# Two state copies and six stores take other places in GpSimd's DMA queue, beside a projection and the loads of cached keys

### Which function is being tuned?

```python
# two layers; each: x <- LN(a*x + 0.5*SwiGLU_1(x)); x <- LN(a*x + Mix(x)); x <- LN(a*x + 0.5*SwiGLU_2(x))
def _project(h, w_in, pos):
    B, T = h.shape[:2]
    q, kvc, kvs, kvw, gt, uv, p = jnp.split(h @ w_in, SPLITS, axis=-1)
    q = _rope(q.reshape(B, T, N_HEADS, HEAD_DIM), pos).reshape(B, T, N_KV_HEADS, GROUP, HEAD_DIM)

    def kv(t):
        t = t.reshape(B, T, 2, N_KV_HEADS, HEAD_DIM)
        return _rope(t[:, :, 0], pos), t[:, :, 1]
...
def _mixer_sample(h, pool_c, pool_s, win_buf, pool_buf, page_table, P):
...
    def full(pool_kv, k_new, v_new):
        past = pool_kv[page_table].reshape(B, -1, 2, N_KV_HEADS, HEAD_DIM)
        k = _pad_seq(jnp.concatenate([past[:, :, 0], k_new], axis=1), SLC_BLOCK)
        v = _pad_seq(jnp.concatenate([past[:, :, 1], v_new], axis=1), SLC_BLOCK)
        return k, v
...
    o_c, o_s = _cmp_slc_attend(q, pos, *keys)
    kwb = jnp.concatenate([win_buf[:, :, 0], kw_], axis=1)
    vwb = jnp.concatenate([win_buf[:, :, 1], vw_], axis=1)
...
    z_ext = jnp.concatenate([pool_buf, p], axis=1)
...
    new = (jnp.stack([kc_, vc_], 2), jnp.stack([ks_, vs_], 2),
           jnp.stack([kwb[:, T:], vwb[:, T:]], 2), z_ext[:, T:], gv)
    return y, new
```

### What was edited?

The copy of the window's 508 old rows (`o_win_s`, 4064 KB for all 8 sequences, from DRAM to DRAM) and that of 11 rows of history (`o_pool_s`, 88 KB) are issued right after GpSimd has built the sample's operand `x_both`, during the first chunk of the projection. The six stores of keys and values wait for the last rotation and for four chunks instead of six, and are issued before the first group of keys. The four groups of keys follow one another in GpSimd's program, and the two stores of the pooling rows come behind them.

```diff
--- before.py
+++ after.py
@@ -498,6 +498,10 @@
                 for a in range(2):
                     last = nc.gpsimd.tensor_copy(both[:, :, a, :], xs[:, a, :, TP:T].bitcast(F32))
                 last.then_inc(both_ready, 1)
+                lw = lambda t, n: t[ds(l, 1)].rearrange(n)
+                ops, ows = lw(o_pool_s, "o b s n -> (o b) s n"), lw(o_win_s, "o b s n -> (o b) s n")
+                pool.dma_start(ops[:, 0:11, :], lw(hist_rows, "o b s n -> (o b) s n")[:, 4:15, :]).then_inc(stored, 16)
+                pool.dma_start(ows[:, 0:508, :], lw(win_rows, "o b s n -> (o b) s n")[:, 4:512, :]).then_inc(stored, 16)
                 for c in range(2, NCH):
                     if c % 2:
                         low_wo(at(l, NWR, c + 1), 1)
@@ -507,20 +511,11 @@
                         sl = slice(n * 4 * CW, (n + 1) * 4 * CW)
                         last = nc.gpsimd.tensor_tensor(wo_lo[:, 0, sl], WO[:, 0, sl], wp_hi[n][:, :].bitcast(F32), ALU.subtract)
                     last.then_inc(wo_split, 1)
-                load_groups(l, B, slc_k, 0)
-                pool.wait_ge(pj_freed, at(l, NPJ, NPJ + NT))
+                pool.wait_ge(rope_ready, at(l, NRP, NRP))
                 own(pool)
-                pool.wait_ge(sp_freed, at(l, NCH, NCH + 1))
+                pool.wait_ge(pj_freed, at(l, NPJ, NT * 4 + NT))
                 own(pool)
-                lw = lambda t, n: t[ds(l, 1)].rearrange(n)
-                pool.dma_start(lw(o_pool_p, "o s n -> (o s) n"), pj[P - 15:P, NT - 1, C_P:C_P + 256]).then_inc(stored, 16)
-                ops = lw(o_pool_s, "o b s n -> (o b) s n")
-                pool.dma_start(ops[:, 0:11, :], lw(hist_rows, "o b s n -> (o b) s n")[:, 4:15, :]).then_inc(stored, 16)
-                pool.dma_start(lw(o_pool_s, "o b s n -> (o b) s n")[:, 11:15, :],
-                               pj[0:NS, NT, C_P:C_P + 256]).then_inc(stored, 16)
-                ows = lw(o_win_s, "o b s n -> (o b) s n")
-                pool.dma_start(ows[:, 0:508, :], lw(win_rows, "o b s n -> (o b) s n")[:, 4:512, :]).then_inc(stored, 16)
-                pool.wait_ge(rope_ready, at(l, NRP, NRP))
+                pool.wait_ge(sp_freed, at(l, NCH, 4 + 1))
                 own(pool)
                 for i, (op, os) in enumerate(((o_cmp_p, o_cmp_s), (o_slc_p, o_slc_s), (o_win_p, None))):
                     c0 = C_KV + 256 * i
@@ -530,7 +525,15 @@
                         pool.dma_start(lw(os, "o s n -> (o s) n"), pj[0:NS, NT, c0:c0 + 256]).then_inc(stored, 16)
                     else:
                         pool.dma_start(ows[:, 508:512, :], pj[0:NS, NT, c0:c0 + 256]).then_inc(stored, 16)
+                load_groups(l, B, slc_k, 0)
                 load_groups(l, B, slc_k, 1)
+                pool.wait_ge(pj_freed, at(l, NPJ, NPJ + NT))
+                own(pool)
+                pool.wait_ge(sp_freed, at(l, NCH, NCH + 1))
+                own(pool)
+                pool.dma_start(lw(o_pool_p, "o s n -> (o s) n"), pj[P - 15:P, NT - 1, C_P:C_P + 256]).then_inc(stored, 16)
+                pool.dma_start(lw(o_pool_s, "o b s n -> (o b) s n")[:, 11:15, :],
+                               pj[0:NS, NT, C_P:C_P + 256]).then_inc(stored, 16)
                 pool.wait_ge(gv_ready, at(l, 1, 1))
                 own(pool)
                 pool.dma_start(lw(o_gv, "o s n -> (o s) n"), pj[0:NS, NT, C_V:C_V + 256]).then_inc(stored, 16)
```

### What did one profiled run look like?

How to read it: one execution, slowest core, us unless ns; L and a number is a source line. 1 busy time by engine, 2 the same in 40 slices (tenths; PEclk the granted TensorE clock), 3 DMA queues, 4 the chain that set the end, 5 groups by cost and what they waited for, 6 DMA issues and landing times.

```text
span 2634.5 us, 46437 instructions
## 1 busy us (share of the span) xinstructions
PE 2482.3 (94%) x17836; PEld 2259.9 (86%) x17836; DVE 1044.8 (40%) x1868; ACT 707.2 (27%) x1117; POOL 327.9 (12%) x326
## 2 busy tenths in 40 slices
PE   8999999989788899999999999999997888999997
PEld 8999888888445899999999998887984567999997
DVE  3222111466665732232442221215656657222514
ACT  3222000232454332232332210003214544222312
POOL 0000000021534100002100000000315331000030
PEclk9999999999898999999999999999997989999999
DMA  4322433210553212222223223331116421222222
GB/s 161 124 91 84 134 114 107 98 66 23 186 163 97 81 65 96 80 108 88 93 76 127 87 88 123 133 125 57 67 40 203 151 91 65 81 96 80 92 88 78
DMA packets 110041, 263.88 MB, mean 100 GB/s; under 512 B 15379, under 2 KB 85170, under 8 KB 91314
## 3 DMA queue, kind: packets, MB, share of 16 engines
q1 hardware_dynamic: 99810, 231.12, 25.5%
q0 software_dynamic: 10080, 30.73, 3.5%
HBM read 256.06 MB, written 14.24 MB: 103 GB/s over the span
## 4 chain that ended last, share of the span: by engine, by line
PE 67%; issue 16%; DVE 7%; ACT 2%; SPq 2%; DVEq 2%; PEld 1%; POOL 1%; DMA 1%; PEldq 0%; ACTq 0%; POOLq 0%
PE PS L554 66%; PEld PS L554 1%; DVEq L1699 1%; DVE Z L1702 1%; DVE H L1702 1%; SPq L373 1%; PE PS L1092 1%; DVE xs L1702 1%; SPq L359 1%; ACT WO L1292 1%; DMA WI<-wi_dram 1%; DVE x L1854 1%; DVE xs L1844 1%; DVE sm L2226 0%; POOL wo_lo L467 0%
## 5 line engine op out<-in xcount | busy, mean ns | idle before, releaser
L554 PE MATMUL PS<-xs,wi_hi 128*128 128x272 f32 x5888 | 1113.7, 289 | 4.2 <-DVE wi_lo L1702 2.5
L554 PEld LDWEIGHTS PS<-xs,wi_hi 128*128 128x128 f32 x5888 | 927.8, 189 | 6.5 <-issue 5.7
L554 PE MATMUL PS<-xs,wi_lo 128*128 128x272 f32 x2944 | 854.3, 290 | 0.0
L554 PEld LDWEIGHTS PS<-xs,wi_lo 128*128 128x128 f32 x2944 | 559.3, 190 | 0.0
L1702 DVE TENSOR_TENSOR wi_lo<-WI,wi_hi 128x2048 fp32r<-128x2048 f32 x80 | 183.4, 2292 | 402.5 <-ACT wi_hi L1292 402.5
L554 PE MATMUL PS<-H,WO 128*128 128x272 f32 x1408 | 327.5, 394 | 1.5
L554 PEld LDWEIGHTS PS<-H,WO 128*128 128x128 f32 x1408 | 266.1, 190 | 60.9 <-issue 7.0
L1292 ACT ACTIVATE wi_hi<-WI 128x2048 fp32r<-128x2048 f32 x88 | 168.6, 1916 | 332.4 <-DMA WI<-wi_dram 332.4
L554 PE MATMUL PS<-h_hi,wo_hi 128*128 128x272 f32 x704 | 202.6, 288 | 0.6 <-POOL wo_lo L467 0.6
L554 PE MATMUL PS<-h_hi,wo_lo 128*128 128x272 f32 x704 | 202.7, 288 | 0.0
L554 PE MATMUL PS<-h_lo,wo_hi 128*128 128x272 f32 x704 | 201.7, 287 | 0.0
(11 more groups left out here) (226 smaller groups left out, 2921.9 us busy)
## 6 DMA issues: line engine op xcount, KB each, us to landing
WI<-wi_dram SPq DMA_DIRECT2D x94, 1024.0 KB, 4.7
WO<-wo_dram SPq DMA_DIRECT2D x42, 1408.0 KB, 6.0
M<-cmp_t_dram SPq DMA_DIRECT2D x256, 128.0 KB, 2.2
M<-slc_k_dram SPq DMA_DIRECT2D x128, 64.0 KB, 2.2
M<-slc_k_dram POOLq DMA_DIRECT2D x128, 64.0 KB, 2.5
M<-slc_v_dram SPq DMA_DIRECT2D x128, 64.0 KB, 2.2
M<-slc_v_dram POOLq DMA_DIRECT2D x128, 64.0 KB, 2.4
o_win_s_dram<-win_rows_dram POOLq DMA_DIRECT2D x2, 4064.0 KB, 3.8
```

Of the source, the lines that this page charges most:

```text
L554: return nc.tensor.matmul(out, lhsT, rhs, start=start, stop=stop, skip_group_check=True)
```

### What were the times without the change?

| | us |
|---|---|
| time, median of 3 runs | 2641.12 (2640.87 to 2641.47) |
| profiled execution, its own time | 2636.18 |
| its span in the trace | 2634.5 |
| TensorE busy in matmuls | 2482.3 (94%) |
| VectorE busy | 1044.8 (40%) |
| ScalarE busy | 707.2 (27%) |
| GpSimd busy | 327.9 (12%) |

### What happened to the run time?

The edit cost 1.3% of the run time.

The changed kernel takes 2675.03 us (median, 2665.33 to 2679.36) against 2640.99 us before, a ratio of 1.013 (95% interval 1.0111 to 1.0148): 34 us more. Its profiled execution took 2679.36 us, its span is 2677.7 us, and the mean granted TensorE clock 0.957.

What follows compares the result with a forecast made beforehand. Where the change acts, the prediction took TensorE to bound the kernel (busy 57.91 of 60 us in the projection). About 3.5 us gained and 2 lost made 1.5 less: 2639.5 us, range 2631 to 2646.

Steps and rivals of the forecast that it cites:

- no change as the likeliest case: Whole kernel: a time within 0.2% of the one before, chance 0.58; faster by over 0.2% 0.25, slower by over 0.2% 0.17.
- The step that failed: Third chunk's weight load, sharing the DMA engines with 4 MB: 8 to 12 us, 0 to 2.5 us reaching TensorE per layer.
- the right collision: Projection: the moved 4 MB copy runs beside the load of the third chunk of weights, which lands in 6.0 us before.
- the right slack: Third chunk in layer 0: GpSimd's split ends at 564.57 us, TensorE begins the chunk at 568.08, 3.5 us of slack.
- its worst case: Third and fourth chunks' loads double, 6 us more each, 5 us lost a layer; no key on the path; about 2651 us.
- The gain: Second half of the selected keys, meeting neither copy nor stores: fewer waits, 2 to 5 us gained in both layers together.

### Why was the prediction wrong?

The prediction was 2639.5 us, 1.5 us less than before, within 2631 to 2646, with no change as the likeliest case; measured are 2675.03 us, 34 more than before.

**The cause.** The 4 MB copy, moved to the first chunk of the projection, meets the load of the third chunk's weights, and this load lands in 23.6 us in layer 0 and 24.4 in layer 1 instead of 6 to 7. TensorE waits 14.8 and 15.5 us for the chunk, 30.3 of the 34 us. With nothing but the two copies moved in the kernel before, it took 2671.7 us (1.0123). With the two copies put back where they stood and the rest of the change kept, it took 2639.8 us (1.0002). With all of the change kept but the 4 MB copy issued 78 us later, behind GpSimd's last split of the projection's weights, it took 2639.8 us too (1.0006).

**The step that failed.** The prediction saw the right collision and the right slack: the copy runs beside this load, and GpSimd's split of the chunk was done 3.5 us before TensorE needed it. It then sized the load as if the DMA engines divided their bytes between two transfers: 6 us become 8 to 12, and 0 to 2.5 us reach TensorE. Even its worst case had 5 us a layer. The loads grew by 17.6 and 17.2 us; less 3.5 us of slack, that leaves about 14 us a layer, near the waits of 14.8 and 15.5. The records show turns by packets instead: one weight packet of 11,264 bytes (0.42 us) for one copy packet of 65,024 bytes (2.4 us). On eight of the sixteen engines there are eight of each, the copy's first, so the load cannot end before the copy does, which takes 23.5 us. With the copy in runs of 4 KB, same bytes and same place, the load landed in 12.1 and 12.5 us and the kernel took 2647.4 us: the amount of bytes alone does not explain 24 us. That test is not a clean measure of the turns, since the copy was also cut in two transfers, and the first weight packet started 5.4 us after the issue, for a reason that stays open.

**The number that was at hand.** The copy's own length stood in the trace before: its packets there run from 694.7 to 716.4 us, 22 us, in sets of eight. The prediction never asked how long the copy runs. The list of DMA issues on the profile's page before misleads here:

```profile
o_win_s_dram<-win_rows_dram POOLq DMA_DIRECT2D x2, 4064.0 KB, 3.8
```

The 3.8 us from issue to landing cannot be this copy's, whose last packet ends 23 us after its issue at 693.34 us. All copies and stores of the states count up one semaphore (`stored`), so what is listed as the landing of one can be that of another; the packets decide.

With 22 us as the landing of a transfer that takes turns with it, less 6 us that the load takes alone and 3.5 us of slack, some 12 to 13 us a layer could have been named as the rival.

**The clock.** The first matmuls behind the wait run at the lower of the two clock levels (1.2 GHz; the granted clock is 0.52 from 581.9 to 585.2 us, and 1.00 behind it): two of them take 0.79 us, 0.48 us some 3 us later and in the kernel before. The Trainium skill (TensorE: Matmul & The Clock Gate, Part 1) has the clock fall to this level when the engine has been idle; the wait of 14.8 us is followed by it here. Half of those 3 us, an estimated 1.5 us a layer, brings 30.3 to about 33 us, close to the 34 by which the medians differ. The profiled executions differ by 43 us, and the one after is the slowest of its four. The other 10 us lie in layer 1: 2.8 are a wait for another load (`cmp_t`), which also stands, with 1.9 us, in the run with the copy 78 us later that lost nothing; about 5 lie behind the projection, where the same work took 67 us at a granted clock of 0.85 instead of 62 at 0.92. Why the clock was lower there was not traced.

**The gain.** 2 to 5 us were expected from keys that meet no copy. The keys did land sooner: the longest landing fell from 13.1 to 7.6 us, and the 1.9 us that TensorE waited for them are gone. But the stretch from the first key's issue to the first value's did not shrink: 84.1 us in each layer before, 84.5 and 85.4 after. GpSimd's third group of keys now waits 12.43 us instead of 6.91 for the buffer that TensorE frees. And with the copy issued between the last weights and the keys, so that neither meets it, the kernel took the time of before: 1.0006 (0.9992 to 1.002). What is gained, if anything, is under 3 us.

### What carries over to other kernels?

Before a long transfer is moved "to where the DMA engines are idle", list the loads that start while it runs, and give each of them the transfer's whole remaining time as its possible landing, not a share of the bandwidth: here a mean DMA share of 0.2 hid a load with 3.5 us of slack. The length of the transfer is read from its packets in the trace before, not from a listed landing where several transfers share a semaphore. A copy in long runs belongs behind the last load that something waits for (2639.8 us here, no loss), or else in shorter runs, which cost 0.35% here instead of 1.3%.

### What did the runs show of the hardware that was not expected?

- A copy of 8 contiguous blocks of 520,192 bytes ran as 64 packets of 65,024 bytes on eight DMA engines, 2.4 us each, and let through one packet of the other queue between two of its own; the other half of the weights had all started 5.9 us after the issue (5.2 without the copy).
- The same bytes as 1,016 runs of 4 KB took no longer (546 to 568 us, as against 547.5 to 571 us beside the weights), but a load on the other queue had its first packet 5.4 us after its issue instead of 1.0, behind some 300 of them.
- Between 552 and 568 us the mean DMA share and rate say nothing of the collision: 235 GB/s moved on average, while one load of 1.4 MB stood for 24 us.
